# Delta rule's last group and its output stage, with none of their 37 products of zeros

## The chip, the cores and the metric

The kernel runs on one core of one Trainium2 chip. The metric is the device time in microseconds of one execution; lower is better. The engines are TensorE (PE; its weight loads are listed as PEld), VectorE (DVE), ScalarE (ACT), GpSimd (POOL) and SyncE (SP), which here issues the loads of the weights.

## The reference

The reference is a two-layer encoder trunk on 256 tokens of 1024 features, in float32. Layer 0 is windowed attention with a dense SwiGLU; layer 1 is a gated DeltaNet with a routed SwiGLU (two of eight experts). The change lies in the DeltaNet; the experts follow it.

```python
def gated_deltanet(h, w_in, conv_w, a_log, dt_bias, norm_g, w_o):
    proj = h @ w_in
    qkv, z, b, a = jnp.split(proj, [...], axis=-1)
    qkv = jax.nn.silu(causal_depthwise_conv(qkv, conv_w))
    ...
    o = chunk_gated_delta_rule(q, k, v, beta, g)      # 16 heads, chunks of 64 tokens
    o = o * lax.rsqrt(jnp.mean(o * o, axis=-1, keepdims=True) + RMS_EPS) * norm_g
    o = o * jax.nn.silu(z)
    return o.reshape(bsz, seq, B_V_DIM) @ w_o

def moe_swiglu(h, w_router, w_gate, w_up, w_down):
    ...
    for e in range(N_EXPERTS):
        out = out + comb[:, e:e + 1] * swiglu(t, w_gate[e], w_up[e], w_down[e])
```

## The kernel before

Tokens lie in two blocks of 128 partitions (`TB` = 2). Weights of the dense stages come as panels of 1024 KB; ScalarE makes the rounded high part `whi` of each and VectorE the rest `wlo`, and a product is three TensorE instructions (`triple`, lines 1411 to 1413).

The DeltaNet runs in four groups (`GROUPS`) of four heads (`GH`). A group, in the order of TensorE's queue: transpose q, k and v of the group to channels (line 1725); transpose the outputs of the group before (`outputs_T`, line 1690); transpose the convolved channels back (lines 1739 and 1751); sums of the decays (line 1746, which signals `R_psum`); the inversion of the triangular blocks in six levels (lines 1794 to 1812); the recurrence over its token blocks (lines 1828 to 1842). Between these steps `filling(place)` puts dense products in, by the table `FILLED`: the next group's projections, and the output products of the group before. In the last group there is no next projection, so only the four output pieces of group 2 are left for filling: none at places 0 and 1, the first at place 2.

VectorE meanwhile gates the finished heads (line 1208, signals `o_done`), runs the convolution steps (line 1100, one for each tap and channel tile), and makes the low part of the outputs (line 1085, `onlo_ready`); its line 1123 reads what line 1746 wrote.

After the last group comes the output stage: `outputs_T` of group 3, then its four output pieces of twelve products each (48 in all), then the transposes and the router, and then the expert stage. That stage takes all 8 experts in turns, with its gate and up products at line 1883 and its down products at line 1900. Its weights come through a ring of 14 slots of 1024 KB, which SyncE fills; a load waits for the product that frees its slot (`panel_used`).

`keep_clock(count, o_)` issues `count` products of a tile of zeros (`spare`, 128 by 512) into a PSUM bank that nobody reads then. It is called at eleven points in the kernel: twice at the start, once in the projections, twice in the last group (lines 1730 and 1735), twice in the output stage (lines 1845 and 1847), and four times in what follows up to the experts.

Each engine runs its own queue in order; semaphores are the only order between them.

Of the kernel before, what the change touches and what calls it, by code (L numbers as in the profile page):

```python
# [42 lines left out]
GROUPS = 4  # L43
# [52 lines left out]
def trunk(nc, x, norm_g, final_norm_g, w_qkv, b_qkv, sinks, w_o, w_in, conv_w, a_log, dt_bias, dn_norm_g,  # L96
# [3 lines left out]
    bank = [psum[:, n * 512:(n + 1) * 512] for n in range(8)]  # L100
# [138 lines left out]
    with ExitStack() as ctx:  # L239
        def sem(name):  # L240
            if name not in sems:
                sems[name] = ctx.enter_context(nc.semaphore(name))
            return sems[name]
# [1163 lines left out]
        def _(pe):  # L1407
# [85 lines left out]
            def keep_clock(count, o_):  # L1493
                for _ in range(count):
                    pe.matmul(o_, spare[:, 0:P], spare[:, :], start=True, stop=True)
# [189 lines left out]
            def outputs_T(g):  # L1685
                pe.wait_ge(sem("o_done"), TB * (g + 1))
                for f in range(2):
                    for kk in range(2):
                        for b in range(TB):
                            i = pe.transpose(bank[f][:, kk * SEQ + b * P:kk * SEQ + (b + 1) * P],  # L1690
                                             group_part(g)[:, b, (2 * f + kk) * P:(2 * f + kk + 1) * P], ident)
                    i.then_inc(sem("on_psum"), 1)
# [12 lines left out]
            for g in range(GROUPS):  # L1705
                done = [0]

                def filling(place):
                    for k in range(done[0], FILLED[g][place]):
                        if g == 0:  # L1710
                            project(1, k)
                        elif g == GROUPS - 1:
                            output_between(g - 1, k)
                        elif k in (4, 5, 10, 11):
                            output_between(g - 1, k - 4 if k < 6 else k - 8)
                        else:
                            project(g + 1, k if k < 4 else k - 2 if k < 10 else k - 4)
                    done[0] = max(done[0], FILLED[g][place])
# [8 lines left out]
                filling(0)  # L1727
                if g == GROUPS - 1:
                    pe.wait_ge(sem("z_scaled"), GROUPS)
                    keep_clock(5, bank[6])  # L1730
                if g:
                    outputs_T(g - 1)
                filling(1)
                if g == GROUPS - 1:
                    keep_clock(14, bank[6])
                pe.wait_ge(sem("convs_ready"), 2 * g + 1)
                for t in range(4):
                    for b in range(TB):
# [103 lines left out]
                            i = pe.matmul(o_, qdecT[:, m, :], S[:, h, :], start=False, stop=True)  # L1842
                    i.then_inc(sem("o_psum"), 1)
            pe.wait_ge(sem("outputs_added"), 2 * (GROUPS - 1))
            keep_clock(14, bank[6])
            outputs_T(GROUPS - 1)
            keep_clock(4, bank[6])
            pe.wait_ge(sem("onlo_ready"), 2 * GROUPS)
            for i in range(4):
                output(GROUPS - 1, i, bank[4 + 2 * (i % 2) + i // 2])  # L1850
# [170 lines left out]
```

## Time and profile before

| | |
|---|---|
| median of 3 runs | 1619.53 us (1615.37 to 1621.17) |
| profiled execution | 1614.5 us, its span 1612.6 us |
| TensorE busy | 1545.8 us, 96% |
| VectorE, ScalarE, GpSimd busy | 559.2, 381.0 and 186.5 us |
| HBM read | 440.87 MB, 278 GB/s over the span |
| chain that ended last | TensorE 87%, VectorE 5%, ScalarE 3% of the span |
| products of zeros (line 1495) | 105, of which 37 in the two places of the change |

The span is the time from the first to the last instruction. The page divides it into forty equal slices and gives the busy share of each engine in tenths. PEclk is the clock that TensorE was granted, as a share of 2.4 GHz: 1.00 or 0.50 (1.2 GHz) in a stretch with one level. TensorE's products are pipelined: each is listed with its full duration, so the distance of their starts is what counts.

### The profile page before, as it was taken

What the parts mean: (1) busy time and instruction counts of PE and PEld (TensorE: products, weight loads), DVE (VectorE), ACT (ScalarE), POOL (GpSimd) and SP (SyncE); (2) the same over time, 40 slices, a digit from 0 to 9 for tenths busy, and PEclk for the clock granted to TensorE, in tenths of its full rate; (3) what the DMA queues carried; (4) which work ended last, traced back from release to release, by engine and by line L of the source; (5) the groups of instructions that cost most, each with busy time, mean ns of one, the idle gap of its engine ahead of it and who ended that gap; (6) DMA issues with size and microseconds to landing.
All of it is one profiled execution on the core that took longest, in us unless ns stands there. A gap on an engine that the chain in (4) does not pass through costs nothing.

```text
span 1612.6 us, 36359 instructions
## 1 busy us (share of the span) xinstructions
PE 1545.8 (96%) x16367; PEld 956.8 (59%) x16367; DVE 559.2 (35%) x807; ACT 381.0 (24%) x605; POOL 186.5 (12%) x182
## 2 busy tenths in 40 slices
PE   8899999998899998899999999999999999999997
PEld 6688999887777876673444433534444435335345
DVE  4654444457574946451102111212021112111213
ACT  5543334455453545320000000000000000000000
POOL 0100000105252522300000000000000000000100
PEclk9799999999999999999999999999999999999998
DMA  9227555543223200099999999999999999999992
GB/s 344 87 76 244 182 183 183 173 167 105 80 80 105 81 25 1 1 383 401 407 411 413 407 409 408 412 408 409 410 412 394 412 406 406 413 397 412 414 401 115
DMA packets 144879, 450.47 MB, mean 279 GB/s; under 512 B 10144, under 2 KB 41408, under 8 KB 130400
## 3 DMA queue, kind: packets, MB, share of 16 engines
q1 hardware_dynamic: 141200, 437.10, 70.3%
q0 software_dynamic: 3536, 11.14, 1.8%
q8 instruction: 129, 2.11, 0.5%
q14 instruction: 14, 0.11, 0.0%
HBM read 440.87 MB, written 7.34 MB: 278 GB/s over the span
## 4 chain that ended last, share of the span: by engine, by line
PE 87%; DVE 5%; ACT 3%; POOL 2%; SPq 1%; issue 1%; DMA 1%; DVEq 0%; POOLq 0%; ACTq 0%
PE banks L1883 36%; PE banks L1900 18%; PE banks L1411 8%; PE banks L1413 8%; PE banks L1412 8%; PE banks L1802 1%; PE banks L1812 1%; POOL qdec L530 1%; ACT whi L618 1%; DMA par<-in_attn_sinks_dram 1%; DVE TT L1191 1%; DVE cvall L1100 1%; PE banks L1794 1%; SPq L393 1%; PE banks L1819 1%
## 5 line engine op out<-in xcount | busy, mean ns | idle before, releaser
L1883 PE MATMUL banks<-ring,xg 128*32 128x512 f32 (+1 forms) x6144 | 583.2, 539 | 0.0
L1883 PEld LDWEIGHTS banks<-ring,xg 128*32 128x32 f32 x6144 | 199.2, 110 | 367.8 <-issue 331.2
L1236 DVE TENSOR_TENSOR ehid<-banks,esil 64x768 f32<-64x768 f32 (+1 forms) x64 | 89.5, 1398 | 715.1 <-ACT esil L849 714.7
L1900 PE MATMUL banks<-ring,ehT 128*32 128x256 f32 x5376 | 296.1, 379 | 0.0
L1900 PEld LDWEIGHTS banks<-ring,ehT 128*32 128x32 f32 x5376 | 173.8, 110 | 122.1 <-issue 9.7
L1411 PE MATMUL banks<-whi,xhi 128*128 128x256 f32 (+1 forms) x688 | 223.8, 325 | 6.8 <-DVE oall L1078 2.1
L849 ACT ACTIVATE esil<-banks 64x1536 f32<-64x1536 f32 (+1 forms) x32 | 41.0, 1282 | 777.9 <-PE banks L1883 777.9
L1412 PE MATMUL banks<-wlo,xhi 128*128 128x256 f32 (+1 forms) x688 | 218.3, 317 | 0.0
L1413 PE MATMUL banks<-whi,xlo 128*128 128x256 f32 (+1 forms) x688 | 218.2, 317 | 0.0
L920 DVE TENSOR_TENSOR wlo<-raw,whi 128x2048 fp32r<-128x2048 f32 x74 | 175.9, 2379 | 79.7 <-ACT whi L618 79.4
L618 ACT CAST whi<-raw 128x2048 fp32r<-128x2048 f32 x74 | 141.0, 1905 | 51.5 <-PE banks L1413 46.4
L1411 PEld LDWEIGHTS banks<-whi,xhi 128*128 128x128 f32 x688 | 131.8, 192 | 19.5 <-issue 4.2
L1413 PEld LDWEIGHTS banks<-whi,xlo 128*128 128x128 f32 x688 | 131.8, 192 | 9.0
L1412 PEld LDWEIGHTS banks<-wlo,xhi 128*128 128x128 f32 x688 | 132.1, 192 | 7.5
L493 POOL TENSOR_SCALAR par<-par 128x4 f32<-128x4 f32 (+2 forms) x17 | 3.3, 196 | 491.3 <-ACT squares L632 252.5
L576 POOL TENSOR_TENSOR rowcol<-par 128x1 f32<-128x1 f32 x8 | 1.6, 199 | 374.1 <-ACT yrow L866 374.1
L584 POOL TENSOR_TENSOR rowcol<-par 128x1 f32<-128x1 f32 x7 | 1.3, 190 | 365.6 <-DVE next_rows L1294 365.6
L1191 DVE TENSOR_TENSOR TT<-TT,banks 128x128 f32<-128x128 f32 x96 | 22.3, 284 | 60.1 <-PE banks L1812 59.5
L1100 DVE SCALAR_TENSOR_TENSOR cvall<-banks,par,cvall 128x255 f32<-128x255 f32 (+2 forms) x96 | 39.5, 474 | 0.6
L1411 PE MATMUL banks<-whi,hhi 128*128 128x512 f32 x88 | 34.8, 395 | 1.4 <-DVE hlo L1034 1.4
L1413 PE MATMUL banks<-whi,hlo 128*128 128x512 f32 x88 | 34.8, 395 | 0.0
L1412 PE MATMUL banks<-wlo,hhi 128*128 128x512 f32 x88 | 34.7, 394 | 0.0
(304 smaller groups left out, 1308.2 us busy)
## 6 DMA issues: line engine op xcount, KB each, us to landing
ring<-in_moe_w_gate_dram SPq DMA_DIRECT2D x112, 1024.0 KB, 14.9
ring<-in_moe_w_up_dram SPq DMA_DIRECT2D x112, 1024.0 KB, 15.6
ring<-in_moe_w_down_dram SPq DMA_DIRECT2D x112, 1024.0 KB, 14.1
raw<-in_dn_w_in_dram SPq DMA_DIRECT2D x24, 1024.0 KB, 5.3
raw<-in_ffn_w_gate_dram SPq DMA_DIRECT2D x11, 1024.0 KB, 5.4
raw<-in_ffn_w_up_dram SPq DMA_DIRECT2D x11, 1024.0 KB, 5.6
raw<-in_ffn_w_down_dram SPq DMA_DIRECT2D x11, 1024.0 KB, 4.9
raw<-in_dn_w_o_dram SPq DMA_DIRECT2D x8, 1024.0 KB, 5.1
```

The source lines that it names most:

```text
L393: sp.dma_start(slot(raw, n, RAW).rearrange("p (k n) -> p k n", k=k), src).then_inc(landed[n % RAW], 16)
L618: act.copy(slot(whi, n, SPLIT), slot(raw, n, RAW)).then_inc(hi_ready, 1)
L849: act.activation(esil[64:P, :, 0:n_], src[0:64, :, 0:n_], ACT.Silu).then_inc(sem("esil_ready"), 1)
L920: dve.tensor_tensor(slot(wlo, n, SPLIT), slot(raw, n, RAW), slot(whi, n, SPLIT).bitcast(F32), ALU.subtract).then_inc(lo_ready, 1)
L1100: i = dve.scalar_tensor_tensor(out=cvall[:, t, s_:], in0=conv_src(t)[:, 0:SEQ - s_], scalar=tap(g, t, w), in1=cvall[:, t, s_:], op0=ALU.mu ...
L1191: dve.tensor_tensor(t_, t_, d_, ALU.subtract).then_inc(sem("TT_ready"), 1)
L1236: i = dve.tensor_tensor(ehid[64 * s:64 * s + 64, 0:TILES * n_ // 2].rearrange("p (t k j) -> p t k j", t=TILES, k=k_), by_row(src, s), by_r ...
L1411: pe.matmul(ps, lhs_hi, wh, start=start, stop=False)
L1412: pe.matmul(ps, lhs_hi, wl, start=False, stop=False)
L1413: return pe.matmul(ps, lhs_lo, wh, start=False, stop=stop)
L1883: last = pe.matmul(bank[first_bank + t][TILE * q:TILE * (q + 1), 0:n_].rearrange("p (s c) -> p s c", s=2), xg[:, t, kt, :], w[q // 2][:, k ...
L1900: i = pe.matmul(token_tile(3, t, q, 256), eT[:, h_:h_ + TILE], w[:, at_:at_ + 256], start=first and m == 0 and k == 0 and t % 2 == 0, stop ...
```

## The change

The four calls of `keep_clock` in the last group and in the output stage go: 5 and 14 products of zeros around the transposes of `outputs_T` of group 2, and 14 and 4 around those of group 3. Each wait that stood beside them stays where it was. The other seven calls stay.

```diff
--- before.py
+++ after.py
@@ -1727,12 +1727,9 @@
                 filling(0)
                 if g == GROUPS - 1:
                     pe.wait_ge(sem("z_scaled"), GROUPS)
-                    keep_clock(5, bank[6])
                 if g:
                     outputs_T(g - 1)
                 filling(1)
-                if g == GROUPS - 1:
-                    keep_clock(14, bank[6])
                 pe.wait_ge(sem("convs_ready"), 2 * g + 1)
                 for t in range(4):
                     for b in range(TB):
@@ -1842,9 +1839,7 @@
                             i = pe.matmul(o_, qdecT[:, m, :], S[:, h, :], start=False, stop=True)
                     i.then_inc(sem("o_psum"), 1)
             pe.wait_ge(sem("outputs_added"), 2 * (GROUPS - 1))
-            keep_clock(14, bank[6])
             outputs_T(GROUPS - 1)
-            keep_clock(4, bank[6])
             pe.wait_ge(sem("onlo_ready"), 2 * GROUPS)
             for i in range(4):
                 output(GROUPS - 1, i, bank[4 + 2 * (i % 2) + i // 2])
```

## Rows read from the trace of the kernel before

**Rows 1.** Page, forty slices: busy tenths of the 16 DMA engines.
```profile
DMA  9227555543223200099999999999999999999992
```

**Rows 2.** Stages: from:to, us, busy us and count per engine, PEclk, DMA share, GB/s.
```profile
617.00:626.00 9.00, 6.53 (x34) 5.05 (x35) 8.70 (x20) 6.58 (x12) 0.67 (x1) 1.00 0.01 2
...
681.00:689.00 8.00, 6.51 (x35) 4.98 (x34) 2.67 (x4) 2.22 (x10) 1.20 (x2) 1.00 0.28 68
689.00:700.00 11.00, 11.00 (x51) 8.93 (x50) 1.48 (x3) 0.00 (x0) 0.00 (x0) 1.00 1.00 391
...
760.00:1560.00 800.00, 800.00 (x10546) 344.75 (x10542) 123.47 (x142) 45.43 (x46) 45.01 (x58) 1.00 1.02 408
```

**Rows 3.** DMA issues, two stretches (720:740, 1400:1500): count, KB, landing us.
```profile
ring<-in_moe_w_gate_dram SPq DMA_DIRECT2D x1, 1024.0 KB, 7.2
...
ring<-in_moe_w_gate_dram SPq DMA_DIRECT2D x13, 1024.0 KB, 18.6
```

**Rows 4.** Chain that ended last: start us, us, what; first expert products.
```profile
719.94 10.44 PE banks L1883 x96
```

**Rows 5.** Timeline, place A: start us, us, engine, line, operation, count, idle before.
```profile
617.56 1.42 PE L1495 MATMUL banks<-spare 128*128 128x512 f32 x5 [0.70 <-DVE oall L1078]
...
619.04 5.01 DVE L1100 SCALAR_TENSOR_TENSOR cvall<-banks,par,cvall 128x255 f32<-128x255 f32 x12
619.17 1.09 PE L1690 MATMUL banks<-tabs,oall 128*128 128x128 f32 x8 [0.19 <-DVE oall L1208]
...
620.02 3.45 PE L1495 MATMUL banks<-spare 128*128 128x512 f32 x14
...
625.16 5.01 DVE L1100 SCALAR_TENSOR_TENSOR cvall<-banks,par,cvall 128x255 f32<-128x255 f32 x12
...
625.19 1.09 PE L1739 MATMUL banks<-tabs,cvall 128*128 128x128 f32 x8 [1.72 <-ACT cvall L780]
...
628.91 1.88 PE L1746 MATMUL banks<-gm,tabs 128*128 128x512 f32 x4
...
631.22 1.28 DVE L1123 TENSOR_TENSOR E<-banks,par 128x512 f32<-128x512 f32 x2
```

**Rows 6.** Timeline, place B.
```profile
681.39 3.45 PE L1495 MATMUL banks<-spare 128*128 128x512 f32 x14
...
685.69 1.09 PE L1690 MATMUL banks<-tabs,oall 128*128 128x128 f32 x8 [0.85 <-DVE oall L1208]
...
686.54 1.17 PE L1495 MATMUL banks<-spare 128*128 128x512 f32 x4
...
688.35 0.51 PE L1411 MATMUL banks<-whi,onhi 128*128 128x512 f32 x1 [0.64 <-DVE onlo L1085]
```

**Rows 7.** Stage table around 380 us.
```profile
379.50:382.00 2.50, 0.39 (x2) 0.00 (x0) 2.50 (x3) 0.00 (x0) 2.50 (x1) 1.00 0.93 291
...
383.50:386.50 3.00, 3.00 (x8) 2.35 (x8) 3.00 (x3) 2.81 (x3) 3.00 (x3) 0.50 0.79 299
```

**Rows 8.** Timeline of TensorE at the low clock, near 67 and 385 us.
```profile
66.95 1.97 PE L1541 MATMUL banks<-tabs,sc 128*128 128x128 f32 x8 [2.14 <-POOL sc L511]
...
383.63 0.63 PE L1412 MATMUL banks<-wlo,xhi 128*128 128x512 f32 x1
...
386.19 0.62 PE L1412 MATMUL banks<-wlo,xhi 128*128 128x512 f32 x1
```

**Rows 9.** Stage table of two long stretches at the low clock.
```profile
62.50:82.50 20.00, 14.08 (x68) 11.44 (x68) 16.53 (x32) 11.14 (x35) 5.69 (x3) 0.50 0.00 1
...
704.50:710.50 6.00, 6.00 (x21) 5.23 (x22) 5.59 (x21) 2.29 (x3) 0.88 (x2) 0.50 1.03 409
```

**Rows 10.** Timeline of TensorE: first products of three inversion levels.
```profile
652.69 0.55 PE L1794 MATMUL banks<-TT,Ac 128*64 128x64 f32 x8 [0.21 <-DVE TT L1191]
...
657.16 0.45 PE L1794 MATMUL banks<-TT,Ac 128*64 128x64 f32 x8
...
660.19 0.45 PE L1794 MATMUL banks<-TT,Ac 128*64 128x64 f32 x8
```

## The prediction

> **What bounds the kernel now.** I read five views in this order: the page, the stage table, the DMA issues, the chain, the timeline.
>
> First the page's forty slices [rows 1]: from the eighteenth on, the DMA engines are full, and so is TensorE. Which of the two sets the pace? The stage table gives TensorE 800.00 us of 800 at granted clock 1.00 and the DMA share 1.02 [rows 2]; the DMA issues of two stretches settle it [rows 3]. From issue to landing a 1024 KB expert panel takes 7.2 us near 730 us and 18.6 us near 1450 us, and a panel alone takes 1.05 MB / 408 GB/s = 2.6 us. So some 3 of the ring's 14 slots are in flight at first and 11 hold landed panels, later some 7 and 7. TensorE eats up a stock that landed before it began, a little faster than the DMA refills it, and the stock never runs out: TensorE never waits. It bounds the expert stage, and **whatever delays its start there, at 719.94 us, delays the end by as much** [rows 4].
>
> Then the timeline ahead of that point, at the two places that the change touches. In the last group's opening (place A, 617 to 631 us) the path runs through VectorE: its convolution steps (line 1100) follow each other from 619.04 us, and line 1123 stands behind them at 631.22 [rows 5]. In the output stage (place B) it runs through ScalarE, GpSimd and VectorE to 688.35 us, and from there through 48 output products on TensorE, which is busy without a pause from 689 to 700 us [rows 2, 6].
>
> **The change part by part.** All 37 products of zeros stand where TensorE waits anyway.
> - The 5 at 617.56 us end at 618.98; the next real instruction, the transposes of line 1690, starts at 619.17 and waited for VectorE's line 1208. 0 us gained.
> - The 14 at 620.02 us end at 623.47; line 1739 starts at 625.19 and waited for ScalarE's line 780. 0 us gained [rows 5].
> - The 14 at 681.39 us end at 684.84; line 1690 starts at 685.69, behind VectorE's line 1208. 0 us gained.
> - The 4 at 686.54 us end at 687.71; the first output product starts at 688.35, behind VectorE's line 1085. 0 us gained [rows 6].
>
> Nothing else leaves with them: the wait on `z_scaled` stays, and they signal no semaphore. Do their reads and writes slow VectorE? Its twelve convolution steps take 5.01 us beside them and 5.01 us without them [rows 5], so no.
>
> What they leave is rest of TensorE. At A it will do no product from about 616.9 to 619.2 us, then 1.09 us of transposes, then nothing for 4.9 us, to 625.2. At B it rests 4.0 us (681.6 to 685.7), does 1.09 us of transposes and rests 1.6 us more. What such a gap does to the granted clock, the trace shows near 380 us: TensorE is busy for 0.39 us of 2.5, and 1.5 us later the clock stands at 0.50, that is at 1.2 in place of 2.4 GHz [rows 7]. My gaps are longer, so I expect a low stretch at A and one at B, where the clock before is 1.00 throughout [rows 2].
>
> The price of a low stretch, from rows at both levels. At the low clock a 128x512 product follows the last one after (386.19 - 383.63) / 6 = 0.43 us [rows 8]; at the full clock fourteen take 3.45 us, the last of them 0.39, so (3.45 - 0.39) / 13 = 0.235 us [rows 6]. That is 0.20 us lost for each. Eight transposes take 1.97 us at the low clock [rows 8] and 1.09 at the full one [rows 5], so 0.9 us lost for each eight. How long does it last? The low stretch of rows 7, with dense work in it, holds for the 3.0 us shown and a little on both sides, call it 3.4; the one before the router lasts 6 us and a little [rows 9]. How much of it falls on work depends on when it began. I take 3.4 us of work at the low clock at each place, with 0 and 6.5 us as ends.
>
> *Place A.* Line 1739's transposes lose 0.9 us and leave 1.4 us of low clock; that is 3 to 4 of the twelve output products, 0.7 us. TensorE comes late by 1.6 us to line 1746, which ended at 628.91 + 1.88 = 630.79. VectorE's line 1123 waits for it and started at 631.22, so 0.4 us is hidden [rows 5]. On the path: **+1.2 us**, taken by the row of the short stretch, since dense products follow here too. Ends: 0 and +3.0 (all of 6.5 us: 0.9 + 11 x 0.20 + 0.4 for line 1746, less 0.4). Who waits behind it: VectorE's whole queue from line 1123 on, and all that hangs on it.
>
> *Place B.* The transposes at 685.69 lose between 0 and 0.9 us, as the clock falls behind or ahead of them: 0.5. They are on the path, since ScalarE and VectorE split their result next. Then 3.4 us of low clock cover 8 of the 48 output products: 8 x 0.20 = 1.6 us, all on the path. **+2.1 us**; ends 0 and +3.9 (0.9 + 15 x 0.20).
>
> What is late next? The first ring loads start behind VectorE's step of 685 us, ahead of B's cost. Loads 9 to 14 wait for output products, but the eight ahead of them are 8 x 2.6 = 21 us of transfers, which hide 3 us. A later start of TensorE leaves the ring fuller; with 3 loads in flight near 730 us, 3.3 us take little more than one. So the expert stage moves as a whole.
>
> Sum: 1.2 + 2.1 = **+3.3 us**, bounds 0 and +6.9. Against the profiled execution (1614.5 us: span 1612.6 and 1.9 around it) that is 1617.8. That execution is 5.0 us under the median of the runs shown, 1619.53; on the median the same difference gives **1623.0 us** (rounded).
>
> A rule on the transposes between the gaps. Near 380 us eight of them stand between the gap and the low clock [rows 7], which leaves open whether they count as activity. The Trainium skill (TensorE: Matmul & The Clock Gate, Part 4, PE-mode transpose) says that a transpose doesn't count as busy for the clock gate the way a matmul does. By the rows the sum is 3.3 us. By that rule line 1739 would not help to end A's low stretch, which would reach some 2 us further into the output products, and B's clock would be low before its transposes: about 0.8 + 0.4 us more, 4.5 us. No row here tells the two apart.
>
> **The rivals.**
> - *The low stretches fall on idle time, or don't come:* they begin right in the gaps and are over when dense work begins. For it: at 3.4 us they are shorter than A's gap. Against it: from 62.5 to 82.5 us the clock stayed low for 20 us in which TensorE was busy for 14.08 only [rows 9], so rest alone doesn't end one. +0 to +1.5 us: 1620.3.
> - *The low clock stays (slower).* One mechanism: once low at A, the sparse work of the last group doesn't raise it. Price: twelve products between the two places, 2.4 us; a level of the inversion takes 4.47 us at the low clock (652.69 to 657.16) and 3.03 at the full one (657.16 to 660.19) [rows 10], so 5.7 us for four; the recurrence of 670 to 682 us, some 9 us of TensorE on the chain of waits at the transposes' ratio (1.97 / 1.09), 7 us; A and B themselves 3.3. In all +18.4 us: 1638. It decides, by costing over 8 us, once the clock is low for about half of 623 to 688 us. For it: the 20 us of rows 9. Against it: the low level of rows 10 is followed at once by a full-clock one, with the same sparse work.
> - *They stood in the way (faster):* their queue delays the instruction behind them. Between the last product's end and that instruction lie 0.19, 1.72, 0.85 and 0.64 us, and each waited for another engine [rows 5, 6], so it gives back 0.2 us at most: 1619.3. For it speaks only that records of queues are coarse.
> - *A low stretch of before moves.* Those at 652.69 and 704.5 us may shift or vanish when the work comes 1 to 3 us later: -3 to +3 us, in every case alike. It widens the range only.
>
> **How the numbers follow.** Forecast (both places pay, +1.5 to +7 us): 0.68. Hidden: 0.20. Low clock stays: 0.08. Faster: 0.04. The range takes in the forecast's bounds, the hidden case, the 3 us of a moved stretch and the spread of the runs of before (1615.37 to 1621.17): 1616 to 1630. About 0.5% (8 us) is what a measurement of this kernel can tell from no change; forecast and hidden case both lie inside. Within 0.5%: 0.88; slower 0.08; faster 0.04.
>
> **What would show it.** Right: a granted clock of 0.50 begins between 619 and 627 us and again between 683 and 690 us; products 0.43 us apart just behind 626 and 688 us; VectorE's line 1123 waits 1 to 2 us for line 1746; the first expert product starts near 723 us; from there to the end nothing changes by more than 1 us. Wrong: the clock stays 1.00 at one place (its term goes), it stays low between 657 and 680 us (the slow rival), or the expert stage itself changes length.

## The result and the profile after

The median is 1625.61 us (1622.93 to 1634.25) against 1619.53 us for the kernel before; the ratio is 1.0037, with a 95% interval of 1.0027 to 1.0048, so the change costs about 6.0 us (4.4 to 7.8). The forecast was 1623.0 us within 1616 to 1630, and "within 0.5%" had 0.88. The profiled execution after takes 1624.15 us, its span 1622.3.

The stage table of the kernel after, as in [rows 2] and around the two places (columns as there: PEclk is the third number from the right):

```profile
617.00:626.00 9.00, 3.10 (x17) 2.90 (x18) 8.86 (x21) 5.38 (x9) 0.00 (x0) 0.72 0.01 2
...
681.00:689.00 8.00, 2.45 (x12) 1.82 (x12) 2.75 (x4) 2.32 (x10) 1.20 (x2) 0.81 0.34 92
689.00:700.00 11.00, 11.00 (x42) 8.77 (x41) 1.28 (x2) 0.00 (x0) 0.00 (x0) 0.83 1.02 407
...
621.50:627.50 6.00, 3.54 (x13) 3.15 (x14) 5.93 (x15) 2.59 (x5) 0.00 (x0) 0.50 0.01 3
638.50:641.50 3.00, 3.00 (x9) 2.35 (x8) 0.00 (x0) 0.00 (x0) 3.00 (x2) 0.50 0.00 0
653.00:656.00 3.00, 2.71 (x50) 2.18 (x46) 1.46 (x6) 1.64 (x6) 2.06 (x3) 1.00 0.04 8
686.00:692.50 6.50, 5.10 (x14) 3.73 (x13) 1.37 (x2) 1.05 (x2) 0.00 (x0) 0.50 0.95 323
```

The clock of the first three rows was 1.00 before [rows 2]. Now it is at 0.50 from at least 621.5 to 627.5 us (A) and from 686.0 to 692.5 us (B). Between them a stretch stands at 638.5 to 641.5 us that wasn't there before, and one is gone: 653 to 656 us is at 1.00, where the first inversion level of [rows 10] had run at the low clock.

Place A in the timeline after, to be laid beside [rows 5]:

```profile
618.04 1.06 PE L1690 MATMUL banks<-tabs,oall 128*128 128x128 f32 x8 [2.40 <-DVE oall L1208]
...
623.96 1.97 PE L1736 MATMUL banks<-tabs,cvall 128*128 128x128 f32 x8 [4.86 <-ACT cvall L780]
625.59 0.78 PE L1411 MATMUL banks<-whi,onhi 128*128 128x512 f32 x1
...
629.50 1.88 PE L1743 MATMUL banks<-gm,tabs 128*128 128x512 f32 x4
...
631.41 1.29 DVE L1123 TENSOR_TENSOR E<-banks,par 128x512 f32<-128x512 f32 x2 [1.35 <-PE banks L1743]
```

Lines 1736 and 1743 are 1739 and 1746 of before. The rest of TensorE is 4.86 us in place of 1.72, the eight transposes take 1.97 in place of 1.09, and VectorE now waits 1.35 us for TensorE. From line 1690 to line 1123 it is 13.37 us in place of 631.22 - 619.17 = 12.05.

Place B and the start of the expert stage, in the chain that ended last of the kernel after (start, us, what):

```profile
685.22 0.64 PE banks L1690 x4
685.88 0.59 ACT onhi L754
686.50 1.38 DVE onlo L1085 x2
687.92 0.79 PE banks L1411
688.71 0.43 PE banks L1412
...
692.13 0.43 PE banks L1411
692.55 0.37 PE banks L1412
692.92 0.23 PE banks L1413
...
721.66 10.44 PE banks L1878 x96
```

The output products follow each other after 0.43 us up to 692.5 us and after 0.23 us from there: some ten of the 48 at the low clock. The first expert product comes 721.66 - 618.04 = 103.62 us behind line 1690 of A; before it was 719.94 - 619.17 = 100.77 us. That is **2.9 us for the change, by this pair of profiles**.

But the two spans differ by 9.7 us. The changed kernel reached A 1.1 us earlier in its profile (618.04 against 619.17 us), so 7.9 us more have to lie behind the first expert products. They have their place too. ScalarE's line 849 steps of the first turn, before and then after:

```profile
793.13 1.44 ACT L849 ACTIVATE esil<-banks 64x1536 f32<-64x1536 f32 x1 [29.52 <-PE banks L1883]
814.67 0.80 ACT L849 ACTIVATE esil<-banks 64x768 f32<-64x768 f32 x1 [20.10 <-PE banks L1883]
```

```profile
794.85 1.44 ACT L849 ACTIVATE esil<-banks 64x1536 f32<-64x1536 f32 x1 [29.52 <-PE banks L1878]
817.49 0.80 ACT L849 ACTIVATE esil<-banks 64x768 f32<-64x768 f32 x1 [21.20 <-PE banks L1878]
```

The step from one to the other is 21.54 us before and 22.64 after; all the other steps are alike within 0.03 us, and much the same 1.1 us comes back in each of seven turns. The expert stage from the first to the last line 849 step (called the expert stage below) is 837.9 us before and 845.6 after: 7.7 us that the prediction held to be none. From there to the end it is 33.1 and 33.4 us. The loads show the slower turns as well: between 1400 and 1500 us their time to landing is no longer the 18.6 us of [rows 3].

```profile
ring<-in_moe_w_gate_dram SPq DMA_DIRECT2D x13, 1024.0 KB, 10.8
```

So two questions: is the expert stage's part the change's, and do the two places carry the rest?

### The profile page after: what moved, and what is told of

It is laid out like the page before. It is cut to its first block, busy times and chain, and to the rows that moved or that the text cites. A ratio compares the mean times of both kernels' runs of the same rounds, so it can differ in the third digit from the quotient of the medians.

```text
span 1622.3 us, 36287 instructions
## 1 busy us (share of the span) xinstructions
PE 1547.6 (95%) x16330; PEld 1144.2 (71%) x16330; DVE 559.6 (34%) x807; ACT 381.3 (24%) x605; POOL 186.5 (11%) x182
## 4 chain that ended last, share of the span: by engine, by line
PE 88%; DVE 5%; ACT 3%; POOL 2%; SPq 1%; issue 1%; DMA 1%; DVEq 0%; POOLq 0%; ACTq 0%
PE banks L1878 36%; PE banks L1895 18%; PE banks L1411 8%; PE banks L1412 8%; PE banks L1413 8%; PE banks L1799 1%; PE banks L1809 1%; POOL qdec L530 1%; ACT whi L618 1%; DMA par<-in_attn_sinks_dram 1%; DVE TT L1191 1%; SPq L393 1%; PE banks L1816 1%; PE banks L1837 1%; PE banks L1982 1%
## 5 line engine op out<-in xcount | busy, mean ns | idle before, releaser
L1878 PEld LDWEIGHTS banks<-ring,xg 128*32 128x32 f32 x6144 | 329.6, 110 | 238.4 <-issue 154.2
L1895 PE MATMUL banks<-ring,ehT 128*32 128x256 f32 x5376 | 305.8, 379 | 1.2
L1895 PEld LDWEIGHTS banks<-ring,ehT 128*32 128x32 f32 x5376 | 236.0, 110 | 67.7 <-issue 14.0
```

Of the source, the lines that this page charges most:

```text
L1878: last = pe.matmul(bank[first_bank + t][TILE * q:TILE * (q + 1), 0:n_].rearrange("p (s c) -> p s c", s=2), xg[:, t, kt, :], w[q // 2][:, k ...
L1895: i = pe.matmul(token_tile(3, t, q, 256), eT[:, h_:h_ + TILE], w[:, at_:at_ + 256], start=first and m == 0 and k == 0 and t % 2 == 0, stop ...
```

## The experiments

The parts in the table are measured in one execution of each kernel, the profiled one: from line 1690 of A to VectorE's line 1123 (A), from there to the first output product of place B (between), from there to the first line 849 step (B), the sum of the three, and the expert stage. The median is that of all timed runs of the kernel, in us.

| kernel | A | between | B | sum | expert stage | median | ratio (95%) |
|---|---|---|---|---|---|---|---|
| before | 12.05 | 57.13 | 53.22 | 122.40 | 837.9 | 1619.53 | |
| e2_plain_a | 12.04 | 57.21 | 53.19 | 122.44 | 847.2 | 1622.49 (one run) | |
| e2_plain_b | 12.04 | 57.16 | 53.21 | 122.41 | 847.8 | 1621.07 (one run) | |
| after | 13.37 | 56.51 | 55.37 | 125.25 | 845.6 | 1625.61 | 1.0037 (1.0027 to 1.0048) |
| e1_same | 13.49 | 59.83 | 55.45 | 128.77 | 847.4 | 1629.42 | 1.0055 (1.0037 to 1.0073) |
| e3_same_b | 13.13 | 55.79 | 55.57 | 124.48 | 847.1 | 1621.10 (one run) | |
| e1_short | 13.54 | 59.73 | 55.50 | 128.77 | 847.6 | 1629.0 | 1.0051 (1.0033 to 1.0068) |
| e1_a_only | 14.15 | 56.93 | 53.22 | 124.30 | 848.7 | 1627.23 | 1.0041 (1.0026 to 1.0056) |
| e3_a_only_b | 13.08 | 55.73 | 53.23 | 122.04 | 848.4 | 1623.46 (one run) | |
| e1_b_only | 12.04 | 57.94 | 55.39 | 125.37 | 847.4 | 1623.49 | 1.0025 (1.001 to 1.0039) |
| e2_half | 13.18 | 55.72 | 55.55 | 124.45 | 848.6 | 1622.87 | 1.0012 (0.9998 to 1.0027) |
| e2_trim | 12.04 | 57.25 | 52.74 | 122.03 | 848.5 | 1621.81 | 0.9999 (0.9988 to 1.0009) |
| e3_cover | 12.04 | 57.17 | 53.20 | 122.41 | 847.9 | 1620.25 | 0.9993 (0.9981 to 1.0004) |
| e3_after_cover | 13.37 | 59.54 | 55.53 | 128.44 | 847.5 | 1622.94 | 1.0015 (1.0003 to 1.0026) |

The kernel before took 1620.32, 1621.73 and 1620.90 us in the three sets of runs (e1, e2, e3), of 20, 23 and 23 runs, each set on another chip; a ratio compares with the kernel before of the same set.

**The kernels unaltered, once more.** The same code in further executions, to see what belongs to a kernel and what to an execution.

> The changed kernel once more, unaltered. In its first profile the stretch from line 1690 at place A to the first expert product grew by 2.9 us (100.8 to 103.6 us) and the expert stage, which the prediction held fixed, grew by 7.7 us, 1.1 us in each of seven turns. If the second part belongs to the kernel, the seven stalls are there again and the stage from the first to the last line 849 step is 845 to 846 us (before: 837.9). If it is a matter of chance from execution to execution, it can be 838 us here and the time is near 1617 us.

> The kernel before, unaltered, for its anatomy in another execution. All five kernels without some or all of the 37 products show an expert stage (first to last line 849 step) of 846 to 849 us; the one profile of the kernel before shows 838 us. If the stage belongs to the kernel, it is 838 us here too and the profiled time near 1615 us. If it varies from execution to execution, it can be 846 us here, and the difference of 7.7 us in the first pair of profiles is mostly no effect of the change.

> The kernel before once more, for the same question: 838 us in both says that it belongs to the kernel, 846 us in one of them that it is chance.

> The changed kernel in a third execution. From line 1690 at A to the first line 849 step the kernel before takes 122.4 us in three executions; the changed one took 125.3 and 128.8. Moved-stretch theory: A's 1.3 to 1.4 us and B's 2.2 us are there again, and only the part between line 1123 and the first product of place B differs (56.5 and 59.8 us; 57.1 before), by where the later low stretches fall; here 125 to 129 us in all. Rival: the 3.5 us more of the second profile belong to A or B themselves; then one of these terms is 3 us or more here.

The first profile of the kernel before is the exception: its two others have the seven stalls too. The queue of weight loads of e2_plain_a, in the first turn:

```profile
795.05 8.78 PEld L1900 LDWEIGHTS banks<-ring,ehT 128*32 128x32 f32 x165
804.19 0.17 PEld L1900 LDWEIGHTS banks<-ring,ehT 128*32 128x32 f32 x5 [0.36 <-issue]
804.94 0.16 PEld L1900 LDWEIGHTS banks<-ring,ehT 128*32 128x32 f32 x5 [0.58 <-issue]
805.67 0.79 PEld L1900 LDWEIGHTS banks<-ring,ehT 128*32 128x32 f32 x17 [0.57 <-issue]
```

Near the end of the turn's second series of down products TensorE gets five loads, waits 0.58 us for nothing that the profile shows, and gets five more. The first profile of before has no such rests there:

```profile
793.68 10.09 PEld L1900 LDWEIGHTS banks<-ring,ehT 128*32 128x32 f32 x192
```

Of fourteen profiled executions thirteen have the stalls, with and without the change. The step of 21.54 us is 22.6 to 23.1 us in all of them, so a stall is 1.0 to 1.6 us. **The 7.7 us are not the change's**; the clear profile happened to be that of before. It is a rare one: of the 83 timed runs of the kernel before (17 beside the result, 66 in the three sets) the fastest took 1615.37 us, more than its 1614.5. With or without the change, the expert stage doesn't follow from what stands ahead of it: with the stalls, the sums 122.0 to 128.8 go with 845.6 to 848.7 us in any order.

The parts ahead of the expert stage behave otherwise. The kernel before repeats A, between and B within 0.1 us. The changed one has A at 13.1 to 13.5 each time, B at 55.4 to 55.6, and "between" at 55.8, 56.5 and 59.8. A and B cost what they cost; the part between is where its executions differ. The sums are 2.9, 6.4 and 2.1 us over before; the last, 124.48 us in all, is a little under the 125 to 129 us expected of it. In e1_same the inversion shows why, in the stage table of that kernel:

```profile
619.50:629.40 9.90, 5.91 (x22) 5.03 (x23) 9.76 (x24) 6.29 (x9) 0.00 (x0) 0.50 0.01 2
640.00:643.00 3.00, 3.00 (x9) 2.32 (x8) 0.00 (x0) 0.00 (x0) 3.00 (x2) 0.50 0.00 0
657.00:663.50 6.50, 6.50 (x72) 5.72 (x68) 1.85 (x7) 2.12 (x8) 1.45 (x3) 0.50 0.00 1
691.20:697.70 6.50, 5.09 (x14) 3.81 (x13) 1.29 (x2) 0.84 (x2) 0.00 (x0) 0.50 0.99 326
```

The low stretch of A is 9.9 us long here, there is one in the output products at 640 us, and the inversion is at the low clock for 6.5 us where before has some three. In the first profile of the changed kernel the inversion had none, which paid for the one at 638.5 us. In the third, e3_same_b, there is no low stretch at all between those of A and B. Its stage table has the inversion at 1.00, where the kernel before is at the low clock in all three of its profiles:

```profile
653.00:656.00 3.00, 2.92 (x54) 2.44 (x50) 1.48 (x6) 1.70 (x7) 0.61 (x1) 1.00 0.00 0
```

That is what makes its part between 55.79 us, 1.4 us under before.

**As many instructions, hardly any work** (e1_short).

```diff
-            def keep_clock(count, o_):
+            def keep_clock(count, o_, n=512):
...
-                    pe.matmul(o_, spare[:, 0:P], spare[:, :], start=True, stop=True)
+                    pe.matmul(o_[:, 0:n], spare[:, 0:P], spare[:, 0:n], start=True, stop=True)
...
-                    keep_clock(5, bank[6])
+                    keep_clock(5, bank[6], 8)
```

(and likewise the other three calls of the two places)

> The kernel before, with its 37 products of zeros cut from 512 columns to 8: as many instructions in the queue as before, next to no work. Clock theory: the low stretches come as in the changed kernel, and line 1690 at A to the first expert product takes 2 to 4 us more than before. If the stalls of the expert stage come from where the instructions stand in TensorE's stream, that stage stays at 838 us here and the total is about 3 us over before; if they come from the later start, the stage takes 845.6 us and the total is some 10 us over in the profiled execution.

All 37 products stand where they stood before, with 8 columns each. Every part agrees with e1_same within 0.1 us: 13.54 to 13.49, 59.73 to 59.83, 55.50 to 55.45, and the medians are 1629.0 and 1629.42. So what the products of zeros gave was work for the array, not instructions in the queue nor a place in its stream. The clock fell although the queue of TensorE had something in it.

**One place at a time** (e1_a_only, e1_b_only, e3_a_only_b).

```diff
-                    keep_clock(5, bank[6])
...
-                if g == GROUPS - 1:
-                    keep_clock(14, bank[6])
```

```diff
-            keep_clock(14, bank[6])
             outputs_T(GROUPS - 1)
-            keep_clock(4, bank[6])
```

> Only the 19 products of zeros of place A are gone. Clock theory: A's term alone, +1.2 us (0 to +3.0) up to VectorE's line 1123 and no low stretch at 685 to 692 us; first expert product about 1 us later. Position theory: another shift of the instruction stream (38 instructions in place of 74), so the expert stage may take 838 or 846 us, with all seven turns alike.

> Only the 18 products of zeros of place B are gone. Clock theory: B's term alone, +2.1 us (0 to +3.9) between VectorE's line 1208 near 685 us and the end of the 48 output products; nothing at A. Position theory: the stream shifted by 36 instructions, the expert stage 838 or 846 us, all seven turns alike.

> Only place A without its products of zeros, in a second execution: the first profile was its fastest run of ten (1622.1 of a median of 1627.2). Moved-stretch theory: A's term is 1.3 to 2.1 us again, B's stage takes 53.2 us as before, and the part between is up to 3 us longer than the 57.1 us of before, with a low stretch in the products at about 638 us and a longer one in the inversion. If it is 57 us again, the median has another cause, in the expert stage.

Without A's the part B stays at 53.22 and 53.23 us; without B's the part A stays at 12.04. The terms are apart as the theory has them. A alone costs 2.1 and 1.0 us; B alone costs 2.2 us, and 0.8 more ahead of it, of which 0.7 come from a clock that fell before the transposes (3.34 us from the first of them to the first output product, in place of 2.66):

```profile
685.26 1.94 PE L1690 MATMUL banks<-tabs,oall 128*128 128x128 f32 x8 [4.15 <-DVE oall L1208]
```

These are the eight transposes of 1.09 us in [rows 6], at the low clock. "Between" is 0.2 us shorter than before in one execution without A's products and 1.4 us shorter in the other: in the second the low stretch of the inversion is gone (the stage table of e3_a_only_b):

```profile
619.80:626.40 6.60, 3.09 (x12) 2.80 (x13) 6.53 (x16) 3.00 (x6) 0.00 (x0) 0.50 0.01 2
640.00:680.00 40.00, 33.23 (x399) 28.68 (x398) 20.60 (x50) 15.98 (x51) 14.28 (x14) 1.00 0.01 2
```

In that execution taking A's products away cost nothing in the end: 122.04 us against 122.40. I had expected a part between up to 3 us longer here, with a stretch at 638 us; both were missing. The median of e1_a_only, 6.9 us over that of before, is more than either of the two profiles shows (1.9 and -0.4 us); neither profile is typical of it. What the other runs had more of is shown below, by the clocks of the timed runs.

**Half of the work** (e2_half): 2, 7, 7 and 2 products in place of 5, 14, 14 and 4.

> Half of the products of zeros at each of the four calls: 2, 7, 7 and 2 in place of 5, 14, 14 and 4. Clock theory: what matters is whether the clock falls; with half the work in the gaps the low stretches come in some executions and not in others, so line 1690 at A to the first expert product takes between the 100.8 us of the kernel before and 3 us more, and the time is within 3 us of before. Rival (each product of zeros counts by itself): half of the whole loss, some 3 to 4 us.

```profile
619.00:622.00 3.00, 1.27 (x6) 0.70 (x4) 2.93 (x9) 1.94 (x3) 0.00 (x0) 1.00 0.00 0
623.50:626.80 3.30, 3.22 (x12) 2.93 (x13) 3.27 (x9) 1.24 (x4) 0.00 (x0) 0.50 0.02 5
685.00:691.60 6.60, 5.82 (x14) 4.07 (x13) 1.29 (x2) 0.58 (x2) 0.00 (x0) 0.50 0.97 337
```

The clock falls at both places all the same, at A for half as long: 3.4 us in place of the 6.8 us of the first changed profile. A costs 1.1 us and B 2.3, nearly the whole price, and the inversion's stretch is gone (55.72): 2.0 us in all. Half of the cover bought nothing at B. The median is only 1.1 us over before, and the interval of the ratio, -0.3 to +4.4 us, takes in no loss as well as the 3 to 4 us of the rival. So by the profile the half fails at both places, by the timed runs it seems to save part of the loss (its interval ends where that of the changed kernel, 1.0027 to 1.0048, begins), and the rival isn't excluded.

**Fewer products of zeros in another place** (e2_trim): 6 in place of 13 behind the router.

> The kernel before with 6 in place of 13 products of zeros behind the router (line 1861). In the profile of before these 13 run at the low clock, 5.1 us in all, and line 1863 stands behind them 2.4 us later than VectorE's masks are ready (709.4 us). Cover theory: products of zeros cost nothing only while they end before the real work is released, so here 2 us come back: the first expert product 2 us earlier and the time 1617 to 1618 us. If the low clock holds on instead, the gain is below 1 us.

```diff
-            keep_clock(13, bank[1])
+            keep_clock(6, bank[1])
```

The kernel before and then e2_trim:

```profile
711.85 0.30 PE L1863 MATMUL banks<-ranks,tabs 128*128 128x24 f32 x2
...
712.22 2.08 PE L1495 MATMUL banks<-spare 128*128 128x512 f32 x8
```

```profile
708.48 2.91 PE L1495 MATMUL banks<-spare 128*128 128x512 f32 x6
...
711.23 0.62 PE L1863 MATMUL banks<-ranks,tabs 128*128 128x24 f32 x2
...
712.10 3.76 PE L1495 MATMUL banks<-spare 128*128 128x512 f32 x8
```

Counted from the first output product (688.35 and 690.14 us), line 1863 comes 2.4 us earlier, but the low stretch that the 13 had worked off now reaches over the eight products of zeros behind it (3.76 us in place of 2.08) and the first real products: 0.5 us are left of the gain, and the ratio is 0.9999. This is the "low clock holds on" case.

**More products of zeros, in the inversion** (e3_cover on the kernel before, e3_after_cover on the changed one).

```diff
                 pe.wait_ge(sem("attn_ready"), g + 1)
+                if g == GROUPS - 1:
+                    keep_clock(5, bank[4])
                 for lv in range(1, LEVELS):
...
                     filling(6 + lv)
+                    if g == GROUPS - 1 and lv == 1:
+                        keep_clock(5, bank[4])
```

> The kernel before with ten products of zeros more, five in each of two waits of the last group's inversion (ahead of line 1794 of the first level and ahead of line 1812). Cover theory: the low stretch that it has at 653 to 656 us goes, line 1123 to the first product of place B takes 55.7 in place of 57.1 us, so 1.4 us less in the profile and about 1619 to 1620 us. If the low stretch only moves to the next levels, 0 to 1 us.

> The changed kernel with the same ten products of zeros in the inversion. Moved-stretch theory: they take the low stretches out of the inversion, whose part of the loss goes (up to 3 us), while A's 1.4 and B's 2.2 us stay: 1623 to 1625 us, ratio to before about 1.002. Rival (the loss lies in A and B alone): no difference to the changed kernel, ratio 1.004 to 1.0055.

The low stretch leaves the inversion, as it should, and comes back 20 us later in the recurrence (stage table of e3_cover):

```profile
653.00:656.00 3.00, 2.92 (x52) 2.44 (x50) 1.45 (x7) 1.48 (x6) 0.61 (x1) 1.00 0.01 3
673.20:676.40 3.20, 3.20 (x16) 3.20 (x17) 0.69 (x1) 0.00 (x0) 0.00 (x0) 0.50 0.00 0
```

The sum is the 122.41 us of before, and the ratio 0.9993 has 1 in its interval. On the changed kernel the inversion is free of low stretches too (stage table of e3_after_cover), but one comes back in the recurrence and B's begins ahead of its transposes, which take 1.94 us:

```profile
650.00:668.00 18.00, 17.10 (x257) 13.68 (x257) 11.88 (x34) 8.48 (x30) 8.92 (x8) 1.00 0.01 2
676.60:679.80 3.20, 3.20 (x17) 3.20 (x16) 0.69 (x1) 0.15 (x1) 0.00 (x0) 0.50 0.00 0
687.00:696.80 9.80, 6.92 (x20) 5.49 (x21) 2.68 (x4) 1.17 (x2) 0.00 (x0) 0.50 0.75 257
```

So its part between is 59.54 us and the profile shows no gain. The median came out at the edge of what was expected of "moved stretches" (the theory that the change also moves the later low stretches, at a price): 1622.94 us, ratio 1.0015 in place of 1.0037. That comparison goes across sets; in the set of e3_after_cover the changed kernel itself ran once, in 1621.10 us. The gain is thus not shown. No version here beats the kernel before by more than the measurement can tell.

**The clocks of all timed runs.** Each timed run has its span and its mean granted clock on record. With two levels, 1.00 and 0.50, the time at the low clock is 2 x (1 - clock) x span. In the mean over the runs of a kernel, beside the kernel before of the same set:

| kernel | runs | at the low clock, us | more than before | time over before, us |
|---|---|---|---|---|
| e1_same | 5 | 73.6 | 29.7 | 8.7 |
| e1_short | 4 | 71.6 | 27.7 | 8.4 |
| e1_a_only | 10 | 65.0 | 21.1 | 6.6 |
| e1_b_only | 10 | 56.5 | 12.6 | 3.7 |
| e2_half | 10 | 53.5 | 7.7 | 2.5 |
| e2_trim | 12 | 49.4 | 3.6 | 0.2 |
| e3_cover | 12 | 42.1 | -4.9 | -0.9 |
| e3_after_cover | 11 | 56.3 | 9.3 | 2.7 |

The kernel before has 43.9, 45.8 and 47.0 us in the three sets, the 17 runs of the changed kernel beside the result 66.7. The loss goes with the time at the low clock, some 0.3 us for each us of it where the difference is large, and among those 17 runs alone it is the same 0.3. The profiled executions of e1_a_only and e3_a_only_b have 49 and 52 us, against 65.0 in the mean of the ten runs: this fits how little of its loss they show. The record of a timed run doesn't say where in the span its low stretches lie; the profiles do. From A to the end of the output products the kernel before has 3.4 us at the low clock in each of its three profiles, the changed one 17.1, 27.3 and 13.7, in the order of their sums 125.25, 128.77 and 124.48 us.

## Why the prediction was right, point by point

- **The 37 products gain nothing where they stand.** Right. Line 1690 at A follows VectorE in the same way with them and without, as do lines 1736 and the first output product.
- **The clock falls in both gaps.** Right, in every profile where the products of a place were gone, halved or cut to 8 columns; never at a place that had them all.
- **Place A, +1.2 us (0 to 3.0).** (Its upper end adds up to 3.1; nothing hangs on it.) Measured 1.0 to 1.5 us in seven of eight, 2.1 in the other. The working held in its steps: transposes 1.97 us, some four products at 0.43 us, 0.4 us of slack ahead of line 1123.
- **Place B, +2.1 us (0 to 3.9).** Measured 2.2 to 2.4 us in the part behind the first output product, in all seven profiles without B's full cover, with 0.7 us more for the transposes in two of them. I had set 8 products at the low clock and 0.5 us for the transposes; it was some ten products and mostly nothing.
- **The sum, +3.3 us (0 to 6.9).** The three profiles of the changed kernel give 2.9, 6.4 and 2.1 us, 3.8 in the mean. The medians give 6.0 (4.4 to 7.8). The sum is thus under-sized by 2 to 3 us against these medians, and by 5.8 against those of e1 (+9.1 us), whose 1629.42 us lies only just inside the range. The term that was mis-sized is the moved low stretch: I gave it -3 to +3 us about a mean of nothing and used it for the range only. Profiles show it at -1.4 to +2.7 us, but the timed runs of the changed kernel spend 20 to 30 us more at the low clock than those of before, where the stretches at A and B are 14 us together in two of its three profiles. Most of what is missing belongs to A: e1_a_only is 6.9 us over before (4.2 to 9.1 by the ratio), beyond A's upper end, e1_b_only 3.2 (1.6 to 6.3). That the forecast held is owed to the allowance for moved stretches in its range; its 3.3 us are the two places, not the whole.
- **"From there to the end nothing changes by more than 1 us."** Wrong for the first pair of profiles, by 7.7 us, and right for the kernel: its unaltered repeats have the same expert stage. The prediction had named a change of that stage as a sign of being wrong. The step that failed is an assumption under the whole sum, that the profiled execution of 1614.5 us differs from the median by nothing in particular. It was the one profiled execution without the seven stalls; 1621 to 1622 us is what the other two have. Since I put the forecast on the median with the same difference, this did no harm. Behind the expert stage, too, executions differ: from the last line 849 step to the end it is 33.1 to 33.6 us in before, after and e3_a_only_b, where the last low stretch begins 14 to 15 us ahead of the end, and 30.5 us in the other eleven, where it begins 5 to 8 us ahead.
- **TensorE bounds the expert stage.** Kept: no load comes late in any profile, whatever the stage's length.
- **The rivals.** "Hidden" (+0 to +1.5 us) is excluded by the medians, though e3_a_only_b shows for one place that it can be so in an execution. "The low clock stays" did not come in full: the longest stretch at A or B in a profile was some 10 us, not 60; e1_same is a small piece of it. The nearest to it is the slowest run of the changed kernel, 1634.25 us, with a granted clock of 0.972: 91 us at the low clock. It has no profile. "They stood in the way" is refuted by e1_short, where their instructions stay and the loss is whole. The rule of the Trainium skill on transposes (TensorE: Matmul & The Clock Gate, Part 4) would give 4.5 us as the prediction worked it out, with B's clock low before its transposes. The profiles of e1_b_only and e3_after_cover have that (1.94 us for the eight), the three profiles of the changed kernel don't (0.64 us for the first four, line 1690 in the chain above). So the case that the rule describes at B happens in some executions, no run tells whether for the rule's reason, and the half about A was not separated. (The eight transposes near 380 us, on which the prediction builds there, stand in the trace at 382.30 us, line 1771, and not in [rows 7] itself.)

## What to carry to other kernels

Ahead of dense work on the path, work of zeros in a wait of TensorE is not idle: it is what kept the clock at 2.4 GHz here. In these gaps all 37 full-width products did it; as many of 8 columns saved nothing of the loss, and half as many of full width a part of it at most. It cost nothing here where it ended before the wait did. Before you cost its removal, add up two things: the products behind the gap at 0.43 in place of 0.23 us, and how the later low stretches move, which can be worth as much as the first. Compare the mean granted clock of all timed runs as well, which cost no profile: it showed here that a profiled execution was not typical. And look at a second profile of the unaltered kernel before you explain a difference between two single ones: here the stalls, 7.7 us of a difference of 9.7, belonged to the execution.

## What the runs showed of the hardware that was not expected

- A hiccup of TensorE's issue, 1.0 to 1.6 us, at one fixed place of the expert turn, in all seven turns of an execution or in none (thirteen to one), with code that is the same. What starts it was not found; the 37 instructions' place in the stream isn't it, since kernels with 37, 19, 18 and none of them have it alike.
- With eight-column products in the gaps the clock fell as with none (e1_short, each part within 0.1 us of e1_same); with half the full-width ones it fell at both places as well (e2_half).
- Taking the inversion's low stretch away with cover brought another 20 us later, at no change of the sum (e3_cover, one profile).
- The time lost over many runs went with the time at the low clock, some 0.3 us for each us.
